# Rotary halves of the prompt queries: a permutation matmul in place of a second weight product

### What does this kernel compute?

```python
def rope(x, pos):
    ...
    x1, x2 = x[..., : d // 2], x[..., d // 2:]
    return jnp.concatenate([x1 * c - x2 * s, x2 * c + x1 * s], axis=-1)

def project(h, pos, norm_g, w_in, qnorm_g, w_uq, w_uk, kvnorm_g):
    ...
    q = jnp.einsum('btc,chd->bthd', rms_norm(cq, qnorm_g), w_uq)
    q_nope = q[..., :MLA_NOPE]
    q_pe = rope(q[..., MLA_NOPE:], pos)
    ...
```

### What was edited?

The tiles pe0s and pe1s no longer multiply a weight with exchanged halves. VectorE multiplies the product pe0 (pe1) by the sines, whose table is rolled by half so that it fits before the exchange; ScalarE and VectorE split the result in high and low; and two matmuls with a 128 x 128 permutation exchange the halves and add the parts. The second set of weights goes. The order of the products is another, too: the rotary tiles stand between the q tiles, in the last batch between the v tiles. The splits of the weights move to earlier places in the queues of ScalarE and VectorE.

```diff
-PRODUCTS = tuple(f"{k}{n}" for k in "kvq" for n in range(HEADS)) + ("pe0", "pe0s", "pe1", "pe1s")
+KEYS = tuple(f"k{n}" for n in range(HEADS))
+PRODUCTS = KEYS + ("v0", "v1", "v2", "v3", "pe0", "q0", "q1", "pe0s", "pe1", "q2", "q3", "pe1s")
...
-LAST_PRODUCTS = [k for k in PRODUCTS if k[0] in "kv"] + [k for k in PRODUCTS if k[0] == "p"] + [k for k in PRODUCTS if k[0] == "q"]
+LAST_PRODUCTS = KEYS + ("pe0", "v0", "v1", "pe0s", "pe1", "v2", "v3", "pe1s", "q0", "q1", "q2", "q3")
...
+        behind = {index[products[n + 1]]: rotated(i, k) for n, (_, i, k) in enumerate(products) if k in ("pe0", "pe1")}
...
                     if k in ("pe0s", "pe1s"):
-                        act.wait_ge(r_ok, 2 * i + int(k[2]) + 1)
+                        act.wait_ge(dve_ok, free[g][1])
                         act.copy(st[:, stage[g] % STAGES, 0, :], turned[:, :]).then_inc(act_ok, 1)
...
+                def sin_high(n):
+                    act.wait_ge(sin_ok, n)
+                    act.copy(by_sin_parts[:, 0, :], by_sin[:, :]).then_inc(sin_hi, 1)
...
                 for g, (what, i, k) in enumerate(tiles):
                     high_part(g)
+                    if g in behind:
+                        sin_high(behind[g])
...
-                    if i == 0 and k == "cq2":
-                        act.copy(w_n[:, 0, :, :, :], raw_q[:, :, :, 0:HD]).then_inc(w_hi, 1)
-                    if what == "prod" and i == 0 and k == "v1":
-                        act.copy(w_p[:, 0, 0, :, :, :], raw_q[:, :, :, HD:])
-                        for n, here, there in halves:
-                            last = act.copy(w_p[:, 0, 1, :, :, here], raw_q[:, :, :, HD + there.start:HD + there.stop])
-                        last.then_inc(w_hi, 1)
+                    if i == 0 and k in ("ckv1", "k1"):
+                        weights(("ckv1", "k1").index(k))
...
                     if k in ("pe0", "pe1"):
                         dve.wait_ge(mm_ok, g + 1)
                         dve.wait_ge(rot_in[i % 2], 16 * (i // 2 + 1))
+                        dve.tensor_tensor(by_sin[:, :], bank, rotT[:, i % 2, 1, :], ALU.mult).then_inc(sin_ok, 1)
                         dve.tensor_tensor(by_cos[:, :], bank, rotT[:, i % 2, 0, :], ALU.mult).then_inc(dve_ok, 1)
                         return
                     if k in ("pe0s", "pe1s"):
                         dve.wait_ge(mm_ok, g + 1)
-                        dve.tensor_tensor(by_sin[:, :], bank, rotT[:, i % 2, 1, :], ALU.mult).then_inc(dve_ok, 1)
-                        dve.wait_ge(dve_ok, free[g][1])
-                        dve.tensor_tensor(turned[:, :], by_cos[:, :], by_sin[:, :], ALU.add).then_inc(r_ok, 1)
+                        dve.wait_ge(dve_ok, free[index["prod", i, k[0:3]]][1])
+                        dve.tensor_tensor(turned[:, :], by_cos[:, :], bank, ALU.add).then_inc(dve_ok, 1)
...
+                def sin_low(n):
+                    dve.wait_ge(sin_hi, n)
+                    dve.tensor_tensor(by_sin_parts[:, 1, :], by_sin[:, :], by_sin_parts[:, 0, :], ALU.subtract).then_inc(sin_lo, 1)
...
                 for g, (what, i, k) in enumerate(tiles):
                     low_part(g)
+                    if g in behind:
+                        sin_low(behind[g])
...
-                    if what == "prod" and i == 0 and k in ("v0", "v3"):
-                        weights(("v0", "v3").index(k))
+                    if what == "prod" and i == 0 and k in ("k1", "k3"):
+                        weights(("k1", "k3").index(k))
...
+                    if k in ("pe0s", "pe1s"):
+                        pe.wait_ge(sin_lo, rotated(i, k))
+                        for a in range(2):
+                            mm = pe.matmul(out, swap[:, :], by_sin_parts[:, a, :], start=(a == 0), stop=(a == 1))
+                        mm.then_inc(mm_ok, 1)
+                        return
```

More of the change, by code:

```diff
@@ L1377, in prompt_latent_prepare @@
         w_n = r.sb("w_n", [P, 2, 3, HEADS, HD], F32R)
-        w_p = r.sb("w_p", [P, 2, 2, 3, HEADS, ROPE], F32R)
+        w_p = r.sb("w_p", [P, 2, 3, HEADS, ROPE], F32R)
+        swap = r.sb("swap", [P, P], F32R)
+        by_sin_parts = r.sb("by_sin_parts", [P, 2, WIDE], F32R)
         st = r.sb("st", [P, STAGES, 2, WIDE], F32R)
@@ L1394, in prompt_latent_prepare @@
         ps = r.ps("ps", [P, BANKS, 512])
-        (chain, sq_ok, ckv_ok, kp_ok, normed, mm_ok, act_ok, dve_ok, w_hi, w_lo, r_ok, kp_out) = [
-            r.sem(n) for n in "chain sq_ok ckv_ok kp_ok normed mm_ok act_ok dve_ok w_hi w_lo r_ok kp_out".split()]
+        (chain, sq_ok, ckv_ok, kp_ok, normed, mm_ok, act_ok, dve_ok, w_hi, w_lo, sin_ok, sin_hi, sin_lo, kp_out) = [
+            r.sem(n) for n in "chain sq_ok ckv_ok kp_ok normed mm_ok act_ok dve_ok w_hi w_lo sin_ok sin_hi sin_lo kp_out".split()]
         z_in = [r.sem(f"z_in{i}") for i in range(BATCHES)]
@@ L1402, in prompt_latent_prepare, with rotated @@
         index = {x: g for g, x in enumerate(tiles)}
+        products = [x for x in tiles if x[0] == "prod"]
+        def rotated(i, k):
+            return 2 * i + int(k[2]) + 1
+        behind = {index[products[n + 1]]: rotated(i, k) for n, (_, i, k) in enumerate(products) if k in ("pe0", "pe1")}
         stored = [k for (_, _, k), o in zip(tiles, stage) if o is not None]
@@ L1465, in load_turned @@
                     if i >= 2:
-                        pool.wait_ge(dve_ok, free[index["prod", i - 2, "pe1s"]][1])
+                        pool.wait_ge(dve_ok, free[index["prod", i - 2, "pe1"]][1])
                     pool.dma_start(rotT[:, i % 2, :, :], t["c_rotT"][:, :, i * WIDE:(i + 1) * WIDE]).then_inc(rot_in[i % 2], 16)
@@ L1506, in _ @@
                     pool.wait_ge(new_out[j], 32 * BATCHES // 2)
-            halves = ((0, slice(0, ROPE // 2), slice(ROPE // 2, ROPE)), (1, slice(ROPE // 2, ROPE), slice(0, ROPE // 2)))
             @block.scalar
@@ L1542, in high_part, with weights @@
                         act.copy(st[:, stage[g] % STAGES, 0, :], ps[:, g % BANKS, :]).then_inc(act_ok, 1)
+                def sin_high(n):
+                    act.wait_ge(sin_ok, n)
+                    act.copy(by_sin_parts[:, 0, :], by_sin[:, :]).then_inc(sin_hi, 1)
+                def weights(n):
+                    if n == 0:
+                        to, of = [x.rearrange("p (h a d) -> p h a d", h=2, a=2) for x in (swap[:, :], ident[:, :])]
+                        for a in range(2):
+                            act.copy(to[:, :, a, :], of[:, :, 1 - a, :])
+                        act.copy(w_p[:, 0, :, :, :], raw_q[:, :, :, HD:]).then_inc(w_hi, 1)
+                    else:
+                        act.copy(w_n[:, 0, :, :, :], raw_q[:, :, :, 0:HD]).then_inc(w_hi, 1)
                 for g, (what, i, k) in enumerate(tiles):
                     high_part(g)
+                    if g in behind:
+                        sin_high(behind[g])
                     if what == "prod" and i + 1 < BATCHES and k in ("k0", "k1"):
@@ L1598, in weights @@
                     if n == 0:
+                        dve.tensor_tensor(w_p[:, 1, :, :, :], raw_q[:, :, :, HD:], w_p[:, 0, :, :, :], ALU.subtract).then_inc(w_lo, 1)
+                    else:
                         dve.tensor_tensor(w_n[:, 1, :, :, :], raw_q[:, :, :, 0:HD], w_n[:, 0, :, :, :], ALU.subtract).then_inc(w_lo, 1)
[L1600 to L1605, removed]
                 def low_part(g):
@@ L1672, in product @@
                         pe.wait_ge(dve_ok, low[index["turn", i, "ckv1"]])
-                    if k in ("q0", "pe0"):
+                    if k == "pe0":
                         pe.wait_ge(dve_ok, low[index["turn", i, "cq2"]])
+                        pe.wait_ge(w_lo, 1)
                     if k == "q0":
-                        pe.wait_ge(w_lo, 1)
-                    if k == "pe0":
                         pe.wait_ge(w_lo, 2)
                     out = ps[:, g % BANKS, :]
+                    if k in ("pe0s", "pe1s"):
+                        pe.wait_ge(sin_lo, rotated(i, k))
+                        for a in range(2):
+                            mm = pe.matmul(out, swap[:, :], by_sin_parts[:, a, :], start=(a == 0), stop=(a == 1))
+                        mm.then_inc(mm_ok, 1)
+                        return
                     n = int(k[2 if k[0] == "p" else 1])
@@ L1692, in product @@
                         else:
-                            w = w_p[:, a, 1 if k[-1] == "s" else 0, c, 2 * n:2 * n + 2, :].rearrange("p h d -> p (h d)")
+                            w = w_p[:, a, c, 2 * n:2 * n + 2, :].rearrange("p h d -> p (h d)")
                             mm = pe.matmul(out, w, xT[:, j, b, c, :], start=first, stop=last)
@@ L3572, in shape_tables @@
         "c_ident": np.eye(P),
-        "c_rotT": np.stack([np.tile(turned[:, 0:ROPE].T, (2, 1)), np.tile(turned[:, ROPE:].T, (2, 1))], axis=1),
+        "c_rotT": np.stack([np.tile(turned[:, 0:ROPE].T, (2, 1)), np.tile(np.roll(turned[:, ROPE:], ROPE // 2, axis=1).T, (2, 1))], axis=1),
```

### What did one profiled run look like?

One profiled execution on the slowest core, in us unless ns is written; L12 is line 12 of the kernel. 1 busy time (PEld: TensorE's weight loads), 2 busy tenths in 40 slices (PEclk: granted clock), 3 DMA queues, 4 the chain that ended last, 5 costly groups with the idle time before them and its releaser, 6 DMA issues. The chain is left out here.

```text
span 2156.4 us, 46989 instructions
## 1 busy us (share of the span) xinstructions
PE 2014.1 (93%) x19805; PEld 1696.3 (79%) x19805; DVE 1447.0 (67%) x2517; ACT 763.0 (35%) x1488; POOL 277.8 (13%) x368
## 2 busy tenths in 40 slices
PE   7899999999999797999899899799899999889998
PEld 6899977799997685777767667588788888768886
DVE  3747645564855525898899888576677777555555
ACT  5423333342332111343334333534444445411110
POOL 1000001000002001232222222101411200000000
PEclk9999999999999999999999999899999999999999
DMA  7323346752237756999999998689938822435442
GB/s 241 118 90 98 128 141 193 236 174 84 84 122 260 250 198 261 382 373 369 365 376 374 356 356 327 223 289 355 296 58 144 146 39 101 156 113 172 153 146 88
DMA packets 205013, 454.78 MB, mean 211 GB/s; under 512 B 15328, under 2 KB 114688, under 8 KB 195600
## 3 DMA queue, kind: packets, MB, share of 16 engines
q0 software_dynamic: 49552, 252.12, 35.5%
q1 hardware_dynamic: 155264, 199.81, 27.9%
HBM read 350.00 MB, written 101.69 MB: 209 GB/s over the span
## 5 line engine op out<-in xcount | busy, mean ns | idle before, releaser
L2815 PE MATMUL sa_ps_s<-sa_turned,keep_q 128*32 128x128 f32 x5120 | 185.3, 278 | 38.2 <-DVE sa_turned L2571 30.0
L1178 PE MATMUL pj_ps<-pj_w,pj_xh_s 128*128 128x256 f32 (+1 forms) x1088 | 194.1, 282 | 0.0
L2815 PEld LDWEIGHTS sa_ps_s<-sa_turned,keep_q 128*32 128x32 f32 x5120 | 134.3, 111 | 66.3 <-DVE sa_turned L2571 40.2
L1178 PE MATMUL pj_ps<-pj_w,pj_xh 128*128 128x256 f32 (+1 forms) x960 | 173.8, 284 | 4.4 <-DVE pj_kT L873 4.4
L1178 PEld LDWEIGHTS pj_ps<-pj_w,pj_xh_s 128*128 128x128 f32 x1088 | 168.0, 190 | 0.3 <-issue 0.3
L2571 DVE STREAM_TRANSPOSE sa_turned<-sa_nat 128x2048 f32<-128x2048 f32 x64 | 146.9, 2295 | 19.9 <-DMA sa_kp<-cache_kpe,keep_index 19.9
L1178 PEld LDWEIGHTS pj_ps<-pj_w,pj_xh 128*128 128x128 f32 x960 | 150.2, 193 | 10.5 <-issue 10.4
L879 DVE TENSOR_TENSOR pj_w<-pj_raw,pj_w 128x1024 fp32r<-128x1024 f32 (+1 forms) x86 | 102.6, 1193 | 77.3 <-ACT pj_w L701 77.1
L1178 PE MATMUL pj_ps<-pj_w,pj_xl_s 128*128 128x256 f32 (+1 forms) x544 | 152.9, 281 | 0.0
L2571 DVE STREAM_TRANSPOSE sa_turned<-keep_nat 128x2048 f32<-128x2048 f32 x64 | 146.7, 2291 | 8.1 <-PEq L85 4.9
L701 ACT CAST pj_w<-pj_raw 128x1024 fp32r<-128x1024 f32 (+1 forms) x86 | 88.1, 1025 | 155.4 <-PE pj_ps L1178 84.2
(11 more groups left out here) (516 smaller groups left out, 4983.2 us busy)
## 6 DMA issues: line engine op xcount, KB each, us to landing
pj_raw<-w_in POOLq DMA_DIRECT2D x32, 1024.0 KB, 7.0
s_zn<-pj_c SPq DMA_DIRECT2D x32, 512.0 KB, 3.0
rm_z<-s_zn SPq DMA_DIRECT2D x16, 768.0 KB, 9.4
s_zt<-pj_c SPq DMA_DIRECT2D x20, 512.0 KB, 3.6
s_x<-pj_late_x SPq DMA_DIRECT2D x32, 256.0 KB, 3.7
s_k<-lp_st SPq DMA_DIRECT2D x16, 512.0 KB, 8.3
s_v<-lp_st SPq DMA_DIRECT2D x32, 256.0 KB, 4.5
s_qn<-lp_st SPq DMA_DIRECT2D x16, 512.0 KB, 5.4
```

The costliest lines, as they stand in the source:

```text
L1178: mm = pe.matmul(ps[:, bank + u, x2 * SW:x2 * SW + w], of[a][:, k, rows_at:rows_at + P], wt[:, b, k, 0:w], start=opens and (x2, k, a, b) = ...
L2815: mm = pe.matmul(ps_s[j * QR:(j + 1) * QR, s, 0:TQ * QR], q32[:, u, c, :], turned[:, s, c, j * TQ:(j + 1) * TQ, :].rearrange("p x q -> p ( ...
```

### What were the times without the change?

| | |
|---|---|
| time, median of 3 runs | 2152.99 us (2151.73 to 2155.72) |
| the profiled execution | 2158.12 us, span 2156.4 us |
| PE busy | 2014.1 us (93%) |
| DVE busy | 1447.0 us (67%) |
| ACT busy | 763.0 us (35%) |
| POOL busy | 277.8 us (13%) |
| this stage's matmuls | 1378.7 us to about 1512.4 us of the span |

### What did the forecast say?

TensorE, until then without a gap, was to wait on VectorE's queue: two middle batches +1.4 us each, first gaining 0.9, last losing 1.5, sum +3.4; with +1.5 to +3 for the clock about +5, so 2158 us, range 2150 to 2165.

### Faster or slower?

Run time stayed within half a per cent, up by 0.25%.

The changed kernel takes 2159.3 us (median of 20 runs) beside 2153.31 us of the kernel before (median of 20): the ratio is 1.0025, interval 1.0014 to 1.0036, so it is slower by 5.4 us (3.0 to 7.8). (The ratio with its interval is worked out from all the runs; it is not the quotient of the two medians, which is 1.0028 and lies within the interval.)

What follows compares the result with a forecast made beforehand.

Steps and rivals of the forecast that it cites:

- The saving: TensorE, eight sine tiles: each falls from nine matmuls to two, so 56 matmuls, 13.1 us of its work, go.
- alternative of 2148 us: Middle batches: VectorE less far behind, four waits near 2 us at full clock, 5 us gained; chance of faster 0.17.
- The wait in the middle batches: TensorE before pe0s: waits about 4.6 us for VectorE's split sine product, making each middle batch 1.4 us longer.
- The clock: TensorE after the new waits: matmuls slow at a lower granted clock, +1.5 to +3 us if one or two waits do this.
- The last batch: Last batch, where v0 and v1 stand behind pe0: loses about 1.5 us by the same reckoning as the middle batches.
- The sum: Whole stage: +3.4 us from the batches, the first gaining 0.9, plus the clock's cost, about +5 us.

### Why was the prediction right?

The prediction was 2158 us, slower, and 2159.3 was measured. The main cause is the one that it named: the permutation needs the product with the sines already split by VectorE, VectorE makes it in its one queue behind the low parts of the v tiles and the next batch's norms, and TensorE, which ran through these batches without a gap before, now stands for 5.45 us in each of the two middle batches, and then runs at a lower clock. The stage grew from 134.0 to 139.7 us, by 5.7, beside 5.4 us (3.0 to 7.8) in the runs; the two middle batches alone lost 8.5 us, of which 3.8 are the lower clock, and the first and last batch gained 2.8. With the new order of products but the second weight product kept, the middle batches were 30.55 and 30.56 us as before, where the change has 34.99 and 34.61; with three of VectorE's four norm steps moved behind the sine's low part the wait fell to 1.28 and 2.49 us, and the stage to 135.1. The mechanism was right; that the total came out within 1.3 us is partly luck, since the terms missed by more and cancelled.

Point by point:

- *The saving.* The prediction counted 56 matmuls of 0.233 us, 13.1 us, as work taken off TensorE, and that was the right size. Little of it was to be had as time, though. With the permutation fed from data that lay ready, no sine being waited for, the stage was 131.5 us, only 2.5 below before. The missing 10.5 us, batch by batch against the full saving: 0.7 in the first, 1.2 in the second, 4.2 in the third (waits for PSUM banks that VectorE had not emptied, and slow matmuls after them), 4.4 in the last, where the attention starts only when SyncE has issued the last stores. The prediction did not see this limit; its alternative of 2148 us, the full saving less four short waits, overrated what could be gained: without any wait for the sine the stage was 2.5 us below before, where the alternative counted on 5 even with them.
- *The wait in the middle batches.* The prediction let VectorE reach v3's low part as late in the batch as before, or 0.6 us earlier, and put four operations of 0.62 us behind it. About 4.6 us of wait was forecast and 5.45 came. VectorE reached v3's low part 20.3 us after the batch's start, where 20.1 less 0.6 was reckoned; the 0.6 us did not come. Without the effect of the clock the middle batches would be 32.9 us, as they were with the wait filled by other matmuls: +2.35 each, where +1.4 was forecast.
- *The clock.* It was priced at 1.5 us for each of one or two waits, and the sum of +5 took in one. Both middle batches paid, 2.1 and 1.7 us by their lengths, 3.8 in all: with 23 unused matmuls put into each of the two waits, the granted clock stayed at 1.00, and the way from the permutation to the next batch took 9.45 us instead of 11.44 in the one and 9.44 instead of 11.05 in the other. In the changed kernel it was 0.80 in the stretch of 10 us that holds the first wait, 0.86 in the next and 1.00 after that. The Trainium skill, TensorE: Matmul & The Clock Gate, section What's actually happening, says that the array's default is the throttled half rate and that activity releases it. The trace agrees: the mean granted clock fell to 0.80 where TensorE had stood still for 5.45 us, and was 1.00 again behind matmuls without a gap.
- *The last batch.* This step failed: the batch was forecast to lose 1.5 us, by the same reckoning as the middle ones, and it gained 1.5, with waits of 0.75 us each before its two permutations. The forecast took VectorE's lag from the trace before, and there ScalarE's wait for its stage buffers to be stored made that lag. The rows of before, timeline of ScalarE and VectorE in the last batch (it starts at 1484.38), the first k0's cast, the second k3's low part:

```profile
1490.36 0.59 ACT L1542 CAST lp_st<-lp_ps 128x512 fp32r<-128x512 f32 x1 [3.52 <-DMA s_v<-lp_st]
...
1495.50 0.69 DVE L1631 TENSOR_TENSOR lp_st<-lp_ps,lp_st 128x512 fp32r<-128x512 f32 x1 [0.59 <-ACT lp_st L1542]
```

  and k3's cast and low part in the timeline after, where the batch starts at 1484.52:

```profile
1490.36 0.59 ACT L1550 CAST lp_st<-lp_ps 128x512 fp32r<-128x512 f32 x1 [0.79 <-PE lp_ps L1712]
1490.98 0.69 DVE L1645 TENSOR_TENSOR lp_st<-lp_ps,lp_st 128x512 fp32r<-128x512 f32 x1 [0.68 <-ACT lp_st L1550]
```

  Before, k3's low part came 11.1 us after the batch's start; now it comes after 6.5, since none of the casts of k0 to k3 waits for a store. That the longer third batch gave the stores this time agrees with the other kernels' traces. Where the third batch took 30.55 us (before), 30.56 (the new order alone) or 31.53 (ready data), k0's cast in the last batch waited 3.52, 5.35 and 2.92 us for a store; where it took 34.61 (the change), 32.91 (the wait filled) or 31.80 us (the norms moved), it waited for none. No run changed this alone.
- *The sum.* +5 was forecast and +5.7 measured in the stage, by errors that cancel: the middle batches, with the clock, lost 8.5 us instead of 4.3 to 5.8, the first gained 1.4 instead of 0.9, the last gained 1.5 instead of losing 1.5.

### What carries over to other kernels?

Before matmuls are traded for an operand that another engine has to make, look where that operand would stand in the other engine's queue, and count from the batch's start when the queue gets there; a chain of 2.6 us became a wait of 5.45 because of what stood ahead of it. An engine that ran ahead of another loses its lead at every point where it needs a fresh result from that other one: before the change TensorE was done with the product tile v3 at 1434.46 and VectorE came to it at 1443.36, 8.9 us later, and TensorE waited for nothing. And a saving on the busiest engine is bounded by the next limit: here a stage whose middle batches had TensorE busy for 10.00 of 10 us gave 2.5 us for 13.1 us of matmuls left out, with no wait for the sine at all.

### What did the runs show that was not expected?

- Stages that are alike in all programs varied more than the change moved: the span less the stage was 2022.4 us before, 2015.3 after, 2012.5 with the norms moved and 2020.4 with the wait filled. The profiled execution of the changed kernel had a shorter span than that of the kernel before, though its stage was 5.7 us longer.
- The attention's first matmul follows the end of SyncE's last store issue by 1.4 us in all six traces, among them the kernel before (1514.68 to 1516.06), after (1513.35 to 1514.73) and the permutation of ready data (1505.73 to 1507.12), though TensorE's own end is 3.7, 3.5 and 8.2 us ahead of the attention. In the first two SyncE ends 0.7 and 0.5 us behind VectorE's last low part, which follows TensorE's last tile; with ready data it ends 3.8 us behind, and there the engine that only issues stores held up the end of the stage.
- 23 extra matmuls in each of the two middle batches, whose results nobody uses, made the stage 3.5 us shorter (139.71 to 136.26), by keeping the clock at 1.00 through a wait.
